# RWKV stage: a next tile's projections, norms, scans and key rates placed in the solving stretch, further preparation between the hops, decayed keys on VectorE

## The chip, the cores and the metric

The kernel runs on one core of one Trainium2 chip. The metric is the device time of a whole execution in microseconds (us), here the median of three runs. The change touches one function, `rwkv`, which takes about a fifth of that time (some 680 to 1680 us of the profiled execution).

## What is computed

The reference is a block with a state-space branch, an RWKV branch and a mixture of experts, followed by a second block. What matters here is the RWKV branch. For each head of 64 channels and each of two directions:

```python
w_raw = (p['rw_w0'] + jnp.einsum('blde,def->bldf', jnp.tanh(xw), p['rw_w2'])).astype(F32)
decay = jnp.exp(-jnp.exp(-jax.nn.softplus(-w_raw) - 0.5))
a = jax.nn.sigmoid(p['rw_a0'] + jnp.einsum('blde,def->bldf', xa, p['rw_a2']))
kk = kk * lax.rsqrt(jnp.maximum(jnp.sum(kk * kk, axis=-1, keepdims=True), 1e-12))
k_eff = k[:, :, None] * (1 + (a - 1) * p['rw_ka'])
...
sa = jnp.einsum('bhvk,bhk->bhv', s, -kk_t)
s = s * w_t[:, :, None, :] + sa[..., None] * (kk_t * a_t)[:, :, None, :] + v_t[..., None] * k_t[:, :, None, :]
```

The outputs of both directions are added, normalised by head (mean, variance), and combined with a bonus term and a gate.

## The kernel before

**Tiles and chunks.** `rwkv` works through eight tiles of 128 channels (two heads), `for i in range(TILES)`. A tile has 768 tokens in six chunks of 128 (four of the sequence, two of the context) and two directions d. The engines run separate programs tied by semaphores, and each engine works strictly in the order written out by hand: PE (`block.tensor`), VectorE (`dve`), ScalarE (`act`), GpSimd (`pool`) and SyncE (`sp`, which issues the DMAs). There is no planner.

**A tile in order.** (1) `prepare`: PE multiplies the decay and rate projections (`lora(0)`, `lora(1)`, L520) and the sums of squares of the keys (L562). ScalarE turns them into `sig`, `aa` (sigmoids, L444 and L448) and `rstd` (a table load, Relu, Ln, Exp, L449 to L457), and into the decays `up` and `down` (L460, L461). VectorE sums the decays along each chunk (`tensor_tensor_scan`, L303), centres them (L306), makes key rates (`keff`, L309, L312), the unit key `kk` (L315), the removal keys `bm` (L318), and the decayed operands `ar`, `bm` (L326 to L334, `ops_ready`). GpSimd makes the decayed keys `km` (L220), then writes identities into `work` (L224). (2) `transposes` (L586, 14 of them, banks 4 and 5, evicted by ScalarE in `evict_transposed`) and `products` (L600), masked by VectorE (`mask_products`, L344 and L348). (3) Seven doubling levels of a triangular inverse: `left` (L622), `right` (L639, L642), `update` on VectorE (L352), `copy_t` on ScalarE. (4) The solving stretch: `solve` (L671) in banks 0 and 1, ScalarE's copy of it (L506), `apply` (L687 to L697) in banks 2 to 5 and Y, and VectorE's `post` (L378 to L383), 12 of them, chunk by chunk and direction by direction.

**From one tile to the next.** The state travels in four hops (`hops`): VectorE scales (L268), PE multiplies with the state in bank HOP (L527), VectorE adds (L273), drains, and PE may start the next. Then PE forms the `outputs` (L535), ScalarE copies them (L426), PE centres (`centred`, L540), ScalarE squares (L430), PE sums (`variance`, L544), ScalarE takes Ln and Exp (`y_rstd`, L434, L436), and VectorE finishes with `readout` during the masks of the next tile. In the kernel before, hops and outputs of tile i-1 are interleaved on PE and ScalarE with the projections, norms and decays of tile i, and on VectorE all four hops come first, then `prepare`.

**Buffers.** PSUM has eight banks of 512 columns. Bank HOP holds hops, centred outputs and bonus, bank Y the outputs. `rw_halves` (`aa`, `keff`) is also the scratch of the doubling levels; `wu` of the solving stretch shares its memory with `bm` and `km`.

## Time and profile before

| | us |
|---|---|
| median of three runs | 5180.09 (5174.33 to 5189.05) |
| the profiled execution | 5175.71 |
| its span, first to last instruction | 5173.9 |

| engine | busy us in the span | share |
|---|---|---|
| PE, matmul | 4418.7 | 85% |
| PE, weight load | 3432.9 | 66% |
| VectorE | 2559.6 | 49% |
| ScalarE | 1586.9 | 31% |
| GpSimd | 537.7 | 10% |

The shares are of the whole kernel, in which `rwkv` is one stage. They say nothing of this stage's limits. These are read from its own timelines, row by row: a row has the start of an instruction (or of some merged, xcount) from the start of the span, its time, engine, line of the kernel, operation, what it writes and reads, its shape, and in brackets how long its engine had been idle and what ended that. PE is the matmul, PEld the weight load. An f32 matmul shows as two passes. In merged rows the time runs from the first start to the last end. "128*64" or "64*128" ahead of the shape is the part of the array, rows by columns, that a matmul uses.

### The profile page before, as it was taken

The page shows a single profiled execution, that of the slowest core. Times are in us where ns is not written, and L with a number is a line of the kernel's source. Part 1 is how long each engine was busy: PE and PEld are TensorE (multiplying, and loading weights), DVE is VectorE, ACT ScalarE, POOL GpSimd, SP SyncE. Part 2 cuts the span into 40 slices and gives each one's busy share as a digit, 9 for nine tenths or more (in the row PEclk, how much of TensorE's full clock was granted, in tenths as well). Part 3 has the DMA queues.
Part 4 walks back from the last instruction along what each step waited for, and adds up shares of the span by engine and source line. Part 5 has one row for each costly group of instructions (what it writes and reads, how often), then busy time and mean ns, then how long its engine had stood idle before and what let it go on. Part 6 is the DMA issues. An engine that isn't in the chain of part 4 may idle for free. (4 is left out here: it accounts for less than half of the span.)

```text
span 5173.9 us, 87972 instructions
## 1 busy us (share of the span) xinstructions
PE 4418.7 (85%) x38358; PEld 3432.9 (66%) x38358; DVE 2559.6 (49%) x3641; ACT 1586.9 (31%) x2492; POOL 537.7 (10%) x480
## 2 busy tenths in 40 slices
PE   7999968888888578795988787788999899787999
PEld 5888847777777355573333274467888787676787
DVE  3556666666676666443111224654443222575553
ACT  3222223333332454432000124433222212663332
POOL 0000021111110356100000002310000000000000
PEclk8999979999999689896999898899999999898999
DMA  6656710000000111425999621021222233112232
GB/s 236 236 196 220 271 61 23 14 14 14 14 6 6 51 53 33 155 83 211 393 411 410 268 97 33 18 101 52 66 63 76 66 108 125 63 62 82 86 98 94
DMA packets 165710, 604.18 MB, mean 117 GB/s; under 512 B 24192, under 2 KB 37376, under 8 KB 139984
## 3 DMA queue, kind: packets, MB, share of 16 engines
q1 hardware_dynamic: 152096, 538.78, 29.2%
q0 software_dynamic: 13232, 59.77, 2.9%
q8 instruction: 304, 4.98, 0.4%
q14 instruction: 78, 0.64, 0.0%
HBM read 527.03 MB, written 71.46 MB: 116 GB/s over the span
## 5 line engine op out<-in xcount | busy, mean ns | idle before, releaser
L1932 PE MATMUL f_acc<-f_a_lo,f_w_hi 128*128 128x512 f32 x4048 | 1029.6, 357 | 64.3 <-DVE f_a_lo L2154 30.5
L1932 PEld LDWEIGHTS f_acc<-f_a_lo,f_w_hi 128*128 128x128 f32 x4048 | 667.2, 190 | 187.7 <-issue 42.0
L1932 PE MATMUL f_acc<-f_a_lo,f_w_lo 128*128 128x512 f32 x2288 | 687.9, 356 | 0.0
L1921 DVE TENSOR_TENSOR f_w_lo<-f_w_raw,f_w_hi 128x1024 fp32r<-128x1024 f32 (+1 forms) x176 | 228.4, 1298 | 542.2 <-ACT f_w_hi L1916 542.2
L1932 PEld LDWEIGHTS f_acc<-f_a_lo,f_w_lo 128*128 128x128 f32 x2288 | 378.0, 190 | 62.9
L1916 ACT CAST f_w_hi<-f_w_raw 128x1024 fp32r<-128x1024 f32 (+1 forms) x176 | 194.7, 1106 | 610.5 <-DMA f_w_raw<-in_ffn_w_up 217.3
L1932 PE MATMUL i_acc<-i_x_hi,i_w_hi 128*128 128x512 f32 (+1 forms) x1024 | 307.1, 355 | 13.8 <-DVE i_x_lo L2709 10.0
L352 DVE COPY_PREDICATED rw_work<-rw_mask_x,rw_big 128x512 f32<-128x512 uint8 x288 | 238.4, 880 | 158.4 <-PE rw_big L642 153.2
L1932 PE MATMUL i_acc<-i_x_lo,i_w_hi 128*128 128x512 f32 (+1 forms) x1024 | 306.1, 354 | 0.0
L1932 PE MATMUL i_acc<-i_x_hi,i_w_lo 128*128 128x512 f32 (+1 forms) x1024 | 305.8, 354 | 0.0
L642 PE MATMUL rw_big<-rw_work,rw_halves 128*64 128x64 f32 x4608 | 261.5, 222 | 1.9 <-issue 1.7
L2554 DVE CUSTOM_DVE_ANT_0 i_sums<-i_mod_rows,i_mod_vec 128x1024 f32<-128x1024 f32 x192 | 236.9, 1234 | 24.1
L639 PE MATMUL rw_big<-rw_halves,rw_work 128*64 128x64 f32 x3840 | 234.6, 222 | 2.0 <-issue 2.0
L642 PEld LDWEIGHTS rw_big<-rw_work,rw_halves 128*64 128x64 f32 x4608 | 229.0, 138 | 2.9 <-issue 2.7
L1336 PE MATMUL ex_big<-ex_w,ex_xe 128*64 128x512 f32 x1024 | 222.5, 592 | 0.7 <-ACT ex_xe L1380 0.7
L1921 DVE TENSOR_TENSOR i_w_lo<-i_w_raw,i_w_hi 128x1024 fp32r<-128x1024 f32 x84 | 102.9, 1225 | 207.8 <-ACT i_w_hi L1916 207.7
L639 PEld LDWEIGHTS rw_big<-rw_halves,rw_work 128*64 128x64 f32 x3840 | 203.5, 138 | 2.6 <-issue 2.3
L622 PE MATMUL rw_big<-rw_work,rw_mg 128*64 128x64 f32 x5376 | 190.6, 222 | 10.7 <-DVE rw_mg L348 7.0
L1932 PEld LDWEIGHTS i_acc<-i_x_hi,i_w_hi 128*128 128x128 f32 x1024 | 168.5, 189 | 45.1 <-issue 9.0
L1464 DVE TENSOR_TENSOR ex_sg<-ex_sg,ex_big 128x512 f32<-128x512 f32 x16 | 11.0, 688 | 364.5 <-ACT ex_sg L1389 364.5
L1932 PEld LDWEIGHTS i_acc<-i_x_hi,i_w_lo 128*128 128x128 f32 x1024 | 169.0, 189 | 27.3
L1932 PEld LDWEIGHTS i_acc<-i_x_lo,i_w_hi 128*128 128x128 f32 x1024 | 168.9, 189 | 27.1
(522 smaller groups left out, 8017.1 us busy)
## 6 DMA issues: line engine op xcount, KB each, us to landing
ex_w<-in_exp_w SPq DMA_DIRECT2D x192, 1024.0 KB, 10.8
i_mod_rows<-in_ada_rows SPq DMA_DIRECT2D x128, 512.0 KB, 4.7
f_w_raw<-in_ffn_w_up SPq DMA_DIRECT2D x88, 512.0 KB, 3.5
i_w_raw<-in_w_in_both SPq DMA_DIRECT2D x44, 512.0 KB, 3.6
f_w_raw<-in_ffn_w_down SPq DMA_DIRECT2D x32, 704.0 KB, 4.0
i_w_raw<-in_w_in_lat SPq DMA_DIRECT2D x40, 512.0 KB, 4.6
pt<-i_stage POOLq DMA_DIRECT2D x22, 768.0 KB, 6.1
f_w_raw<-in_hgrn_w_both SPq DMA_DIRECT2D x24, 512.0 KB, 3.5
```

Source lines behind the costliest of these rows:

```text
L352: return dve.copy_predicated(out, mask, data)
L622: last = pe.matmul(in_halves(T_BANK[n % 2], q, m, lv), mg[:, slot(BA, d, c, h), m[0]:m[1]], work_ap(xs_at + ((d * 6 + c) * 2 + h) * CH + ( ...
L639: pe.matmul(in_halves(X_BANK[n % 2], q, m, lv), work_ap(x_at + m[0], [[1, 64]]), t1_ap(n % 2, t_at + (d << lv), split(lv)), start=True, st ...
L642: last = pe.matmul(in_halves(XT_BANK[n % 2], q, m, lv), t1_ap(n % 2, t_at + m[0], [[1, 64]]), work_ap(x_at + ((1 - d) << lv), split(lv)), ...
L1336: last = pe.matmul(big[64 * half:64 * half + 64, 2 * par + m, :], xe[:, kh * KH + k, e * CAP:(e + 1) * CAP], w13[kh][:, m, half, k], start ...
L1464: dve.tensor_tensor(sg[:], sg[:], big[:, 2 * par, :], ALU.mult)
L1916: act.copy(self.view(self.w_hi, u), self.view(self.w_raw, u)).then_inc(self.hi_done, 1)
L1921: dve.tensor_tensor(self.view(self.w_lo, u), self.view(self.w_raw, u), self.view(self.w_hi, u).bitcast(F32), ALU.subtract).then_inc(self.r ...
L1932: op = pe.matmul(acc[:, a:b], part[:, k], xs[:, k0 + k, a:b], start=(first and k == 0 and part is w_hi and xs is x_hi), stop=(last and k = ...
L2554: last = dve.tensor_tensor_reduce(self.junk[:], self.slot[b % self.SLOTS][:], self.vec[:, v], 1.0, 0.0, ALU.mult, ALU.add, self.res[:, b, ...
```

## The change

The names used below are those of the diff.

- On PE the projections and norms of tile i+1 are cut into ten pieces (`piece`): eight projections (decay then rate, direction 0 then 1, 512 then 256 columns) and two norms. All go through bank HOP, one at a time. They are placed in the solving stretch of tile i, one after each `solve` and one after each `apply`.
- ScalarE evicts each (`evict_piece`) behind its copies of the solutions; the table load, Ln and Exp of the norm (`key_norms`) and the decays (`decays`) follow after the stretch.
- On VectorE `early` places scans, centring and key rates of tile i+1 behind the posts of tile i. `late` puts unit key, two removals and one decayed key between the halves of the four hops, and the rest after them. The wait for the outputs (`y_ready`) moves to just before the first write of `ar[..., 1]`.
- The decayed keys move from GpSimd to VectorE.
- On PE the two transposes of the values come between the hops, and `outputs`, `centred` and `variance` come ahead of the transposes of the operands. On ScalarE `y_copy`, `y_square` and `y_rstd` come together, ahead of the eviction of transpose 2.
- Tile 0's pieces run ahead of its loop, the last tile has none after it.

The diff, cut to its core:

```diff
+        N_PIECES = 10
+        LORA_PIECES = [(m, d, a, b) for m in range(2) for d in range(2) for a, b, _ in PIECES]
...
-                    pool.wait_ge(keff_done, i + 1)
-                    for d in range(2):
-                        pool.wait_ge(decays_done, 2 * i + d + 1)
-                        pool.tensor_tensor(km[:, d], chunks(keff[:, d]), key_decay(d), ALU.mult).then_inc(km_done, 1)
-                    pool.drain()
...
+                def hop(i, n, between=None):
...
+                    if between is not None:
+                        between()
+                    dve.drain()
+                    dve.wait_ge(hop_ready, 4 * i + n)
...
+                def running(i, d):
+                    dve.wait_ge(piece_done, N_PIECES * i + 2 * d + 2)
+                    dve.tensor_tensor_scan(run[:, d].rearrange("p c n -> p (c n)"), keep[:], sig[:, d].rearrange("p c n -> p (c n)"), 0.0, ALU.mult, ALU.add)
+
+                def centred_run(i, d):
+                    dve.drain()
+                    dve.tensor_tensor(sig[:, d], run[:, d], run[:, d, :, 64:65].to_broadcast([P, 6, CH + 1]), ALU.subtract).then_inc(run_ready, 1)
+
+                def key_rate(i, d):
+                    dve.wait_ge(piece_done, N_PIECES * i + 2 * d + 6)
+                    dve.tensor_scalar(keff[:, d], aa[:, d], par[:, i % 2, 11:12], col[:, i % 2, 7:8], ALU.mult, ALU.add)
+
+                def key_rated(d):
+                    if d == 0:
+                        dve.drain()
+                    dve.tensor_tensor(keff[:, d], keff[:, d], rk[:, 1], ALU.mult)
...
+                def early(i, k):
+                    if k == 0:
+                        pads()
+                    elif k in (3, 5):
+                        running(i, k == 5)
+                    elif k in (6, 7):
+                        centred_run(i, k - 6)
+                    elif k in (8, 9):
+                        key_rate(i, k - 8)
+                    elif k in (10, 11):
+                        key_rated(k - 10)
+
+                def unit_key(i):
+                    dve.wait_ge(rstd_done, i + 1)
+                    dve.scalar_tensor_tensor(kk[:], rk[:, 1], par[:, i % 2, 10:11], rstd[:], ALU.mult, ALU.mult)
+
+                def removal(d):
+                    dve.scalar_tensor_tensor(bm[:, d], chunks(kk[:]), -1.0, chunks(aa[:, d]), ALU.mult, ALU.mult)
+
+                def decayed_key(i, d):
+                    dve.wait_ge(decays_done, 2 * i + d + 1)
+                    dve.tensor_tensor(km[:, d], chunks(keff[:, d]), key_decay(d), ALU.mult)
+
+                def late(i):
+                    if i:
+                        hop(i - 1, 1, lambda: unit_key(i))
+                        hop(i - 1, 2, lambda: removal(0))
+                        hop(i - 1, 3, lambda: removal(1))
+                        hop(i - 1, 4, lambda: decayed_key(i, 0))
+                    else:
+                        unit_key(i)
+                        dve.drain()
+                        removal(0)
+                        removal(1)
+                        dve.drain()
+                        decayed_key(i, 0)
                     for d in range(2):
                         r_e = (up[:, 0, :, 1:], down[:, 1, :, 0:CH])[d]
                         a_e = (up[:, 0, :, 0:CH], down[:, 1, :, 1:])[d]
+                        if d:
+                            decayed_key(i, 1)
+                        dve.tensor_tensor(bm[:, d], bm[:, d], key_decay(d), ALU.mult)
                         dve.tensor_tensor(ar[:, d, :, 0], chunks(kk[:]), a_e, ALU.mult)
                         if d == 0:
                             dve.tensor_tensor(fac[:, 0, 0:3], up[:, 0, 0:3, CH], down[:, 0, 1:4, 0], ALU.mult)
                             dve.tensor_tensor(fac[:, 0, 4:5], up[:, 0, 4, CH:], down[:, 0, 5, 0:1], ALU.mult)
                             dve.tensor_tensor(fac[:, 0, 5:6], up[:, 0, 5, CH:], down[:, 0, 0, 0:1], ALU.mult)
+                            if i:
+                                dve.wait_ge(y_ready, i)
                         else:
                             dve.tensor_tensor(fac[:, 1, 1:6], down[:, 1, 1:6, 0], up[:, 1, 0:5, CH], ALU.mult)
+                        dve.tensor_tensor(ar[:, d, 0:4, 1], chunks(rk[:, 0, 0:LAT]), r_e[:, 0:4], ALU.mult).then_inc(ops_ready, 1)
...
-                    for c in range(6):
-                        for d in range(2):
-                            post(i, c, d)
+                    for k in range(12):
+                        post(i, k // 2, k % 2)
+                        if i + 1 < TILES:
+                            early(i + 1, k)
...
+                def evict_piece(i, k):
+                    act.wait_ge(piece_ready, N_PIECES * i + k + 1)
+                    if k >= 8:
+                        a, b, _ = PIECES[k - 8]
+                        act.activation(rstd[:, a:b], big[:, HOP, 0:b - a], ACT.Relu, bias=tiny[:, 0:1]).then_inc(piece_done, 1)
+                        return
+                    m, d, a, b = LORA_PIECES[k]
+                    out = chunks(aa[:, d, a:b]) if m else sig[:, d, a // CH:b // CH, 1:]
+                    act.activation(out, chunks(big[:, HOP, 0:b - a]), ACT.Sigmoid, bias=par[:, i % 2, 6 + 2 * m + d:7 + 2 * m + d]).then_inc(piece_done, 1)
+
+                def key_norms(i):
                     act.preload_act_table_set("natural_log_exp_and_others")
                     act.drain()
                     act.activation(rstd[:], rstd[:], ACT.Ln, bias=tiny[:, 2:3])
                     act.drain()
                     act.activation(rstd[:], rstd[:], ACT.Exp, scale=-0.5).then_inc(rstd_done, 1)
+
...
+                    key_norms(i)
+                    decays(i)
                     for k in range(14):
+                        if i and k == 2:
+                            y_copy(i - 1)
+                            y_square(i - 1)
+                            y_rstd(i - 1)
                         evict_transposed(i, k)
...
+                        if more and c:
+                            evict_piece(i + 1, 2 * c - 2)
+                            evict_piece(i + 1, 2 * c - 1)
...
+                def piece(i, k):
+                    if k == 0:
+                        pe.wait_ge(par_in, 64 * i + 64)
+                        if i > 1:
+                            pe.wait_ge(out_done, i - 1)
+                    else:
+                        pe.wait_ge(piece_done, N_PIECES * i + k)
+                    if k >= 8:
+                        a, b, _ = PIECES[k - 8]
+                        if k == 8:
+                            pe.wait_ge(sq_done, i + 1)
+                        pe.matmul(big[:, HOP, 0:b - a], blockones[:], rstd[:, a:b], start=True, stop=True).then_inc(piece_ready, 1)
+                        return
+                    m, d, a, b = LORA_PIECES[k]
+                    rows = slice(64 * d, 64 * d + 64)
+                    pe.matmul(big[:, HOP, 0:b - a], lora_w[rows, i % 2, m], small[rows, m, a:b], start=True, stop=True).then_inc(piece_ready, 1)
...
+                    if i:
+                        pe.wait_ge(wu_copied, 6 * i)
+                        pe.wait_ge(post_done, 12 * i)
+                        hop(i - 1, 1)
+                        transposes(i, 0)
+                        hop(i - 1, 2)
+                        transposes(i, 1)
+                        hop(i - 1, 3)
+                        hop(i - 1, 4)
+                        outputs(i - 1)
+                        centred(i - 1)
+                        variance(i - 1)
+                    else:
...
                         if c < 5:
                             solve(i, c + 1)
+                        if i + 1 < TILES and c < 5:
+                            piece(i + 1, 2 * c)
                         apply(i, c)
+                        if i + 1 < TILES and c < 5:
+                            piece(i + 1, 2 * c + 1)
```

## Rows read from the trace of the kernel before

**Rows 1.** Timeline of VectorE, passages into tiles 1 and 7: start us, us, instructions, [idle before].
```profile
811.15 0.62 DVE L268 SCALAR_TENSOR_TENSOR rw_sf<-rw_st,rw_fac,rw_g 128x128 f32<-128x128 f32 x2
...
842.86 2.48 DVE L344 TENSOR_TENSOR rw_mg<-rw_big,rw_mask_g 128x512 f32<-128x512 f32 x4 [3.97 <-PE rw_big L600]
...
1539.75 0.35 DVE L268 SCALAR_TENSOR_TENSOR rw_sf<-rw_st,rw_fac,rw_g 128x128 f32<-128x128 f32 x1
...
1570.74 2.48 DVE L344 TENSOR_TENSOR rw_mg<-rw_big,rw_mask_g 128x512 f32<-128x512 f32 x4 [3.25 <-PE rw_big L600]
```

**Rows 2.** Timeline of VectorE, last posts of tile 0.
```profile
808.95 0.35 DVE L383 SCALAR_TENSOR_TENSOR rw_st<-rw_big,rw_fac,rw_blockones 128x128 f32<-128x128 f32 x1 [0.56 <-PE rw_big L697]
...
810.25 0.29 DVE L378 TENSOR_TENSOR rw_mt<-rw_big,rw_blockones 128x128 f32<-128x128 f32 x1
```

**Rows 3.** Timeline of PE, first passage and tile 0's products.
```profile
736.28 1.17 PE L600 MATMUL rw_big<-rw_ar,rw_bk 64*128 64x128 f32 x16
737.37 0.33 PE L586 MATMUL rw_big<-rw_ident,rw_ar 128*128 128x128 f32 x1
...
813.25 1.46 PE L562 MATMUL rw_big<-rw_rstd,rw_blockones 128*128 128x512 f32 x4
814.54 0.61 PE L527 MATMUL rw_big<-rw_st,rw_mt 128*128 128x128 f32 x4
...
816.52 1.56 PE L520 MATMUL rw_big<-rw_small,rw_lora_w 64*128 64x512 f32 x8
818.01 0.71 PE L527 MATMUL rw_big<-rw_st,rw_mt 128*128 128x128 f32 x4
```

**Rows 4.** Timelines of VectorE and GpSimd, first passage; L318 over all tiles (ns min/median/max).
```profile
819.67 3.43 DVE L303 TENSOR_TENSOR_SCAN rw_work<-rw_keep,rw_work 128x774 f32<-128x774 f32 x2
...
824.94 1.27 DVE L309 TENSOR_SCALAR rw_halves<-rw_halves,rw_par,rw_col 128x768 f32<-128x768 f32 x2
826.28 1.83 DVE L312 TENSOR_TENSOR rw_halves<-rw_halves,rw_rk 128x768 f32<-128x768 f32 x2
...
829.12 4.57 DVE L318 SCALAR_TENSOR_TENSOR rw_bk<-rw_kk,rw_halves 128x768 f32<-128x768 f32 x2
...
828.19 4.68 POOL L220 TENSOR_TENSOR rw_bk<-rw_halves,rw_work 128x768 f32<-128x768 f32 x2 [90.61 <-DVE rw_halves L312]
...
L318 DVE SCALAR_TENSOR_TENSOR rw_bk<-rw_kk,rw_halves x16: 959/2304/2427, 710.7 to 1559.9; 128x768 f32<-128x768 f32 x16
```

**Rows 5.** Timeline of all engines after the last tile.
```profile
1660.13 0.62 DVE L268 SCALAR_TENSOR_TENSOR rw_sf<-rw_st,rw_fac,rw_g 128x128 f32<-128x128 f32 x2
...
1661.58 0.61 DVE L268 SCALAR_TENSOR_TENSOR rw_sf<-rw_st,rw_fac,rw_g 128x128 f32<-128x128 f32 x2
...
1665.45 3.42 PE L535 MATMUL rw_big<-rw_ar,rw_st 128*128 128x128 f32 x16 [0.73 <-DVEq L274]
...
1673.28 0.63 ACT L436 ACTIVATE rw_yq<-rw_yq 128x512 f32<-128x512 f32 x1
```

**Rows 6.** Windows after the last tile: busy us (count) per engine, then PEclk, DMA.
```profile
1661.00:1662.00 1.00, 0.46 (x2) 0.46 (x3) 0.88 (x4) 0.00 (x0) 0.00 (x0) 0.77 0.09 16
...
1668.00:1669.00 1.00, 0.88 (x6) 0.69 (x5) 0.00 (x0) 0.09 (x1) 0.00 (x0) 0.82 0.00 0
```

**Rows 7.** Timeline of all engines, first evicted operand and first product of tile 1.
```profile
837.47 0.27 ACT L475 COPY rw_av<-rw_big 128x128 f32<-128x128 f32 x1 [6.36 <-PE rw_big L586]
...
841.07 2.60 PE L600 MATMUL rw_big<-rw_ar,rw_bk 64*128 64x256 f32 x16
```

**Rows 8.** Timelines of ScalarE, VectorE and PE in tile 0.
```profile
697.99 0.93 ACT L441 ACTIVATE rw_rstd<-rw_rk,rw_par 128x768 f32<-128x768 f32 x1 [6.99 <-DVE rw_val L260]
...
705.41 1.28 ACT L449 ACT_TABLE_LOAD   x1
...
709.56 1.02 DVE L315 SCALAR_TENSOR_TENSOR rw_kk<-rw_rk,rw_par,rw_rstd 128x768 f32<-128x768 f32 x1 [1.39 <-ACT rw_rstd L457]
...
722.55 2.13 PE L600 MATMUL rw_big<-rw_ar,rw_bk 64*128 64x256 f32 x16
```

More of the change, by code:

```diff
@@ L294, in readout, with pads @@
                         dve.tensor_tensor(outp[:], bank(Y), ys[:], ALU.mult).then_inc(out_done, 1)
[L296 to L297 removed]
+                def pads():
                     dve.memset(sig[:, :, :, 0:1], 0.0)
                     dve.drain()
[L300 to L323 removed]
@@ L389, in _ @@
                     shift_step(0, k)
+                dve.drain()
+                for k in range(12):
+                    early(0, k)
                 for i in range(TILES):
-                    if i:
-                        dve.drain()
-                        hops(i - 1)
-                    prepare(i)
+                    dve.drain()
+                    late(i)
                     for c in range(6):
@@ L409, in _ @@
                             shift_step(i + 1, n - 3)
-                    for c in range(6):
-                        for d in range(2):
-                            post(i, c, d)
+                    for k in range(12):
+                        post(i, k // 2, k % 2)
+                        if i + 1 < TILES:
+                            early(i + 1, k)
                 dve.drain()
-                hops(TILES - 1)
+                for n in range(1, 5):
+                    hop(TILES - 1, n)
                 for step in range(5):
@@ L502, in _ @@
                         copy_t(i, n)
-                    act.preload_act_table_set("sigmoid_and_others")
+                    more = i + 1 < TILES
+                    if more:
+                        act.preload_act_table_set("sigmoid_and_others")
+                        key_squares(i + 1)
                     for c in range(6):
@@ L514, in _ @@
                 HALF = ((0, 64), (64, 128))
-                def lora(m, i, ready):
-                    for a, b, _ in PIECES:
-                        for d in range(2):
-                            rows = slice(64 * d, 64 * d + 64)
-                            last = pe.matmul(flat[:, 1024 * d + a:1024 * d + b], lora_w[rows, i % 2, m], small[rows, m, a:b], start=True, stop=True)
-                    last.then_inc(ready, 1)
+                def piece(i, k):
[14 more added lines that the diff above has]
+                    pe.matmul(big[:, HOP, 0:b - a], lora_w[rows, i % 2, m], small[rows, m, a:b], start=True, stop=True).then_inc(piece_ready, 1)
                 def hop(i, n):
@@ L577, in transposes @@
                         pe.wait_ge(tr_copied, 14 * i + k - 1)
-                    else:
-                        pe.wait_ge(rstd_done, i + 1)
+                    elif k == 0 and i == 0:
+                        pe.wait_ge(shifted, 1)
                     if k < 2:
@@ L701, in _ @@
                 pe.wait_ge(edge_done, 1)
+                for k in range(N_PIECES):
+                    piece(0, k)
                 for i in range(TILES):
-                    prepare(i)
-                    for k in range(8):
-                        if k == 2:
-                            if i:
-                                variance(i - 1)
-                            pe.wait_ge(ops_ready, 2 * i + 1)
-                            pe.wait_ge(km_done, 2 * i + 1)
+                    if i:
[11 more added lines that the diff above has]
+                    else:
+                        transposes(i, 0)
+                        transposes(i, 1)
+                    pe.wait_ge(ops_ready, 2 * i + 1)
+                    for k in range(2, 8):
                         transposes(i, k)
                     pe.wait_ge(ops_ready, 2 * i + 2)
-                    pe.wait_ge(km_done, 2 * i + 2)
                     for c in range(6):
```

102 lines of the change are left out of this document (18 added, 84 removed).

## The prediction, made before the change was run

> **What bounds the kernel now.** Only the function rwkv is touched. The chain of waits that ended last belongs to another stage of the kernel, so I read rwkv's own stretch, 680 to 1680 us, in order of time: first the VectorE timeline, to find where a tile's work waits, then PE and ScalarE beside it. A tile takes 121.3 us (first mask of tile 1 at 842.86, of tile 7 at 1570.74, six tiles apart) [rows 1]. Most of that is the doubling levels (`left`, `right`, `update`), which the change leaves alone. What it works on is the passage from one tile to the next: from the first hop operation on VectorE (L268) to the first mask of the next tile (L344) 31.7 us pass in the first of the seven passages and 31.0 in the last [rows 1]. I use 31.4. In that passage VectorE works nearly without a gap (hops, scans, centring, key rates, unit key, removals, decayed operands [rows 1, 4]), and PE waits for the operands. Ahead of it lies the solving stretch (`solve`, `apply`, `post`), where it is the other way round: VectorE's idle time there is released by PE, as before post 8 at 808.95 [rows 2]. So the change moves VectorE's work to where VectorE has room, but PE's work to where PE has none. The question is which is more.
>
> **1. Projections and norms into the solving stretch (PE).** Ten pieces (five of 512 columns, five of 256) go between `solve` and `apply`. The two norm pieces, 768 columns, took 1.29 us as the old L562 group (813.25 to 814.54) [rows 3], so 512 columns cost 0.86 us, 256 cost 0.43, and one of the two passes that a matmul makes over 128 columns 0.107. The old projection groups did four matmuls in 1.49 us (816.52 to 818.01) [rows 3] because the two directions, on rows 0 to 63 and 64 to 127, ran beside each other; four matmuls one after the other would be 2 x 1.29 = 2.58. The new pieces take one direction at a time with an eviction between, so each pays in full: 5 x 1.29 = 6.45 us on PE, which has no cover, since every post of the chunk waits behind it.
> Each piece also changes the shape of the array: solve and apply work in 128x64 tiles, a projection in 64x128, a norm in 128x128. The rows show what a change costs: sixteen L600 of 128 columns on two row halves, 8 x 0.107 = 0.86 us of streaming, take 1.09 until the transposes behind them start (736.28 to 737.37), 0.23 over; the L520 group takes 1.49 against 1.28, 0.21 over [rows 3]; and from L562 to L527, where the shape stays, nothing is added (1.29 for 1.28). Ten pieces are 20 changes. Some of them may hide in the weight load, so the bounds are 0 and 20 x 0.23 = 4.6 us; I take 0.15 for one, 3.0 us, since the rows lie nearer to the upper bound than to nothing.
> The Trainium skill, TensorEngine Tiling (Array Packing), section Key Properties, says that changing the tiling mode, not just the tile, drains TensorE. It gives no time. The rows that change shape agree with it. By the rule none of the 20 changes is free, and the sum would go by the upper bound: 1.5 us a passage and some 11 us in all more than I forecast; by a reading in which the weight load hides them it would be rival A.
> Evictions: a piece may start when ScalarE has emptied the one bank (HOP). A ScalarE pass of 512 columns takes 0.63 us [rows 5]; an even piece is covered by `apply` (20 to 40 passes of 128 columns on two halves of the array, 1.1 to 2.1 us), an odd one (256 columns, so under 0.63) by the next `solve` (16 such passes, 0.86 us). I count no stall; without that cover it would be up to 0.6 us a piece, 6 us a tile.
>
> **2. Scans, centring and key rates into the posts (VectorE).** Two scans of 1.7 us, two subtractions and four key-rate operations [rows 4] go between the posts. PE needs post k only when it fills the same bank again for post k+4, and VectorE waited for PE before most posts, so scans and subtractions (some 5.3 us) cost nothing until post 8. From there on nothing is free. Post 8 came at 808.95 [rows 2]; now 6.0 us of pieces (all but the last) and 2.7 us of changes lie ahead of it. Behind it VectorE runs back to back: post 8 0.35, key rates 2 x 0.65, posts 9 and 10 2 x 0.5, products 2 x 0.9, post 11 and the drains 0.5: 5.0 us to the first hop operation (posts 10 and 11 with the drain were 810.25 to 811.15). Before, that distance was 811.15 - 808.95 = 2.2. So the first hop operation comes 6.0 + 2.7 + 5.0 - 2.2 = 11.5 us later than before (8.8 if the changes of shape are free, 13.0 if they cost all of 0.23). This is what the passage has to win back.
>
> **3. The passage itself.** A bare hop, as in the last tile where nothing lies between, takes 1.45 us (1660.13 to 1661.58) [rows 5]. Each now holds one preparation operation of 0.9 to 1.0 us (unit key, two removals, one decayed key), and VectorE is the longer side, so a hop takes 2.4 and PE's hop matmul hides under it even at half clock. The norm that the first needs is ready: after the last eviction come a table load, Ln and Exp. From the table load at 705.41 to the unit key at 709.56 it was 4.15 us with the 0.9 us eviction in it [rows 8], so about 3.2, against the 4 us or so that VectorE still works. Four hops: outputs start 9.4 us after the first hop operation.
> GpSimd no longer multiplies keys. It ran beside the removals (4.68 us from 828.19) and these took 4.57 us for two, 2.3 each, where the least of the 16 is 0.96 [rows 4]. The gain on VectorE is 2.6 us, the two decayed keys cost it 1.9.
> After the last hop, ScalarE and PE do copy, centring, square, variance, Ln and Exp in one piece, since both queues now hold it ahead of transpose 2 and its eviction. Before, these ran in between and hid behind VectorE. The last tile shows the same chain with nothing between: outputs at 1665.45, Exp started at 1673.28 and 0.63 long: 8.46 us [rows 5]. The clock there fell to 1.2 GHz within 1661 to 1662, 4 us after the dense work, with hops alone on PE, and rose within 1668 to 1669, after 3.4 us of outputs [rows 6]. PE is as thinly used in the new hop stretch (a hop in 2.4 us, six transposes), so I expect the same, and 0.7 us more where the rise comes later (centring or variance at half clock).
> VectorE is not late here: behind the hops are 2.1 us to the wait for the outputs (which end 3.4 us after they start), 0.7, then 3.4 for the other direction, 17 us after the first hop operation; the y chain ends at 9.4 + 8.5 + 0.7 = 18.6. Then ScalarE evicts. Before, first eviction to first product took 837.47 to 841.07, 3.6 us, at 1.2 GHz, and 1.79 to the first mask [rows 1, 7]. With two transposes ready and at 2.4 GHz I take 3.0 and 1.2. Sum: 22.8 us from first hop operation to first mask against 31.4, a gain of 8.6. With the later start, a passage becomes 11.5 - 8.6 = 2.9 us longer; seven give +20.
>
> **4. Tile 0.** Its ten pieces go through the one bank with nothing beside them. The square is at 697.99 [rows 8], the evictions start 0.9 later, and each pair costs 1.3 us of matmul at 2.4 GHz (2.6 at 1.2) and about 1.3 of evictions and waits: 2.6 to 3.9 us, the first matmul being done already. The tenth is evicted at 712 to 716.5, the norm done 3.2 later, 715.3 to 719.7, against 709.56. From there to the first product it took 13.0 us (to 722.55) [rows 8], now 11.2 without the contention. So 4 to 8 us are lost; I take 6.5. The tail after the last tile stays as it is, since hops and readout there are unchanged. DMA issues don't move: SP waits for the same shifts and readouts. GpSimd's identity copies still start at the second operand, ahead of the masks.
>
> **Sum.** +20 + 6.5 = +26. The profiled execution took 5175.71 us, span 5173.9 within it, and would take 5202; it stands 4.4 below the median of the runs, 5180.09, so the median would be 5206.
>
> **Rivals.**
> A. The changes of array shape are free, hidden in the weight loads. For it: weights of the next piece can load early. Against: both rows. Then the start is 8.8 late, a passage 0.2 longer, total +1 + 6.5: 5188.
> B. Not slower, by the clock: free shapes, and the transposes of the values between the hops keep PE at 2.4 GHz through the passage. It decides if the granted clock stays 1.00 until the outputs. They then take 2.0 instead of 3.4, and the 0.7 falls away too: 2.1 less a passage, (0.2 - 2.1) x 7 + 4 = -9 with tile 0 at its low end: 5171. Against: in the last tile bare hops lost the clock [rows 6].
> C. The single bank or the y chain is worse: all changes cost 0.23 and the clock stays at 1.2 GHz to the first product (centring, variance and transposes 2.0 more). (0.2 + 4.2 + 2.0) x 7 = 45, tile 0 at its upper end 8: 5233. For it: both rows of shape changes. Against: in the last tile the clock was back after the outputs [rows 6].
> D. The preparation operations cost nothing between the hops, because VectorE waits there for PE longer than I count (hop matmuls at half clock), and the changed shapes are half hidden: 4 us less a passage than forecast, (2.9 - 4) x 7 + 6.5 = -1: 5179. A gain of over 0.3% needs 6 us a passage less than forecast, of which I find no row.
>
> **Numbers.** 0.3% (15.5 us) is about what a measurement can tell from no change. Forecast (5193 to 5225) 0.55, A 0.15, B 0.09, C 0.09, D 0.07, something that I don't see and that gains 0.05. Faster by over 0.3% comes from the last, from B at its end and a part of D: 0.10. Within: A, most of B and D, the lower edge of the forecast: 0.27. Slower: 0.63. Range 5174 to 5229: from just above B to near C, leaving 2 in 10 out. It carries the shape changes (0 to 4.6 us a tile, -19 to +11) and the clock (-15 to +14).
>
> **What would show it.** Step 1: the last group of `apply` 6.45 us later after the first `solve` than now, plus a gap around each piece. Step 2: the first hop operation 11 to 12 us later after the first `solve` than now. Step 3: removals at 1.0 us; hop cycles 2.4; outputs at half clock; no transpose of operands before the variance ends; 22 to 23 us from hop to mask. Step 4: first product of tile 0 at 727 to 731. The prediction is wrong if PE's gaps at the pieces are nil, if evictions stall PE, or if hop to mask is below 19 us.

## The result and the profile after

The changed kernel took 5208.61 us (median of six runs, 5200.90 to 5226.51) against 5177.56 for the kernel before in the same comparison (six runs, 5166.71 to 5189.05): a ratio of 1.0061, interval 1.0042 to 1.0079. It is slower by some 0.6%, as forecast (5206). The profiled execution took 5206.06 us, span 5204.3, against 5175.71 and 5173.9.

I cut the stage at instructions that both kernels have and take each length from the timelines: the square of the keys on ScalarE, the first mask of each tile, the first `solve` matmul on PE, the first hop operation on VectorE, and the last write of `rw_outp`.

| stretch | before, us | after, us | difference |
|---|---|---|---|
| tile 0: square to first mask | 25.88 | 38.18 | +12.30 |
| first mask to first `solve`, sum of eight | 590.14 | 586.09 | -4.05 |
| first `solve` to first hop operation, sum of eight | 125.00 | 207.63 | +82.63 |
| first hop operation to first mask, sum of seven | 219.62 | 168.39 | -51.23 |
| last first hop operation to last `rw_outp` | 20.95 | 19.02 | -1.93 |
| the stage | 981.6 | 1019.3 | +37.7 |
| the rest of the kernel | 4192.3 | 4185.0 | -7.3 |

The third line is 15.6 against 27.4 to 27.7 us in each of the seven tiles that have pieces. The fourth is 31.4 against 25.13, 25.03, 25.05, 25.29, 21.57, 21.46 and 24.86.

**The solving stretch on PE**, tile 0, the old [rows 2, 3] in their new surroundings. Timeline rows: start, us, engine, line, operation, xcount, then idle time before in brackets.

```profile
806.98 0.28 PE L705 MATMUL rw_big<-rw_av,rw_work 128*64 128x128 f32 x1
...
817.33 1.09 PE L705 MATMUL rw_big<-rw_av,rw_work 128*64 128x128 f32 x16
818.35 1.12 PE L577 MATMUL rw_big<-rw_small,rw_lora_w 64*128 64x512 f32 x2
819.40 0.44 PE L721 MATMUL rw_big<-rw_bkt,rw_bk 128*64 128x128 f32 x4
...
831.62 0.39 PE L731 MATMUL rw_big<-rw_bk,rw_bkt 128*64 128x128 f32 x4
```

No row of PE in this stretch has idle time ahead of it (the view shows 0.15 us and more), and in all seven tiles each eviction had ended at least 0.44 us before the next piece began, so no eviction stalls PE. The sixteen `solve` passes stream 0.86 us and hold the engine 1.02; the piece streams 0.86 and holds it 1.05. So each change of shape costs 0.16 to 0.19. In the kernel before, where `apply` follows without a change of shape, the same sixteen passes held PE 0.87 us:

```profile
801.96 1.04 PE L671 MATMUL rw_big<-rw_av,rw_work 128*64 128x128 f32 x16
802.83 0.39 PE L687 MATMUL rw_big<-rw_bkt,rw_bk 128*64 128x128 f32 x4
```

**The end of the stretch and the hops on VectorE**:

```profile
829.53 0.35 DVE L415 SCALAR_TENSOR_TENSOR rw_st<-rw_big,rw_fac,rw_blockones 128x128 f32<-128x128 f32 x1 [1.32 <-PE rw_big L731]
...
834.42 0.61 DVE L264 SCALAR_TENSOR_TENSOR rw_sf<-rw_st,rw_fac,rw_g 128x128 f32<-128x128 f32 x2
834.96 1.01 DVE L329 SCALAR_TENSOR_TENSOR rw_kk<-rw_rk,rw_par,rw_rstd 128x768 f32<-128x768 f32 x1
836.04 0.61 DVE L271 SCALAR_TENSOR_TENSOR rw_st<-rw_big,rw_fac,rw_sf 128x128 f32<-128x128 f32 x2
836.77 0.61 DVE L264 SCALAR_TENSOR_TENSOR rw_sf<-rw_st,rw_fac,rw_g 128x128 f32<-128x128 f32 x2
837.30 0.95 DVE L332 SCALAR_TENSOR_TENSOR rw_bk<-rw_kk,rw_halves 128x768 f32<-128x768 f32 x1
...
859.55 2.48 DVE L376 TENSOR_TENSOR rw_mg<-rw_big,rw_mask_g 128x512 f32<-128x512 f32 x4 [8.16 <-PE rw_big L634]
```

Post 8 is the last that PE releases (829.53); from there VectorE runs without a gap to the first hop operation. The removal key now takes 0.95 us, not 2.3 [rows 4]. The last row is the point: VectorE, which used to set the passage, now stands idle for 8.16 us before the mask.

**What it waits for**, PE and ScalarE in the same passage:

```profile
843.59 3.78 PE L593 MATMUL rw_big<-rw_ar,rw_st 128*128 128x128 f32 x16 [1.07 <-DVEq L272]
848.04 2.07 PE L598 MATMUL rw_big<-rw_ys,rw_centre 128*128 128x512 f32 x2 [0.68 <-ACT rw_ys L461]
850.80 2.07 PE L602 MATMUL rw_big<-rw_yq,rw_blockones 128*128 128x512 f32 x2 [0.69 <-ACT rw_yq L465]
852.67 0.42 PE L622 MATMUL rw_big<-rw_ident,rw_ar 128*128 128x128 f32 x1
...
857.78 2.58 PE L634 MATMUL rw_big<-rw_ar,rw_bk 64*128 64x256 f32 x16
...
853.67 0.63 ACT L471 ACTIVATE rw_yq<-rw_yq 128x512 f32<-128x512 f32 x1
854.20 0.25 ACT L509 COPY rw_av<-rw_big 128x128 f32<-128x128 f32 x1
```

Outputs, centring, square, variance, Ln and Exp run as one chain, and only then is the first operand evicted (854.20). Centring and variance take 2.07 us. The windows (busy us and count of PE, PEld, VectorE, ScalarE, GpSimd; granted clock as a share of 2.4 GHz; DMA share, GB/s) say why; first this passage, then that into tile 5:

```profile
832.00:834.00 2.00, 0.42 (x6) 0.45 (x5) 1.91 (x4) 1.86 (x3) 0.00 (x0) 1.00 0.00 0
834.00:836.00 2.00, 0.70 (x7) 0.46 (x5) 1.89 (x4) 2.00 (x4) 0.00 (x0) 0.78 0.00 0
...
856.00:858.00 2.00, 2.00 (x10) 1.22 (x10) 0.00 (x0) 1.45 (x6) 1.40 (x2) 0.50 0.04 8
858.00:860.00 2.00, 2.00 (x16) 1.68 (x16) 0.45 (x1) 0.43 (x2) 0.00 (x0) 0.75 0.00 0
...
1353.00:1357.00 4.00, 2.64 (x10) 1.62 (x10) 2.73 (x4) 1.18 (x2) 0.00 (x0) 0.88 0.00 0
1357.00:1361.00 4.00, 2.56 (x15) 1.43 (x15) 1.25 (x3) 2.85 (x10) 2.68 (x3) 1.00 0.01 2
```

With hops and six short transposes alone on PE, the clock falls to 1.2 GHz within 834 to 836. In this passage it comes back with the products (858 to 860), in that into tile 5 at the end of the outputs. With the same instructions, the one takes 25.1 us and the other 21.6.

**Tile 0**, ScalarE's evictions and the unit key they lead to:

```profile
699.08 0.67 ACT L486 ACTIVATE rw_work<-rw_big,rw_par 128x512 f32<-128x512 f32 x1
701.05 0.47 ACT L486 ACTIVATE rw_work<-rw_big,rw_par 128x256 f32<-128x256 f32 x1 [1.31 <-PE rw_big L577]
703.69 0.69 ACT L486 ACTIVATE rw_work<-rw_big,rw_par 128x512 f32<-128x512 f32 x1 [2.16 <-PE rw_big L577]
...
723.31 1.02 DVE L329 SCALAR_TENSOR_TENSOR rw_kk<-rw_rk,rw_par,rw_rstd 128x768 f32<-128x768 f32 x1 [5.28 <-ACT rw_rstd L493]
```

### The profile page after: what moved, and what is told of

Read it like the earlier page. It is cut to its first block and busy times, and to the rows that moved or that the text cites. A ratio compares the mean times of both kernels' runs of the same rounds, so it can differ in the third digit from the quotient of the medians.

```text
span 5204.3 us, 87989 instructions
## 1 busy us (share of the span) xinstructions
PE 4477.8 (86%) x38358; PEld 3448.5 (66%) x38358; DVE 2550.4 (49%) x3657; ACT 1597.8 (31%) x2530; POOL 499.3 (10%) x464
## 5 line engine op out<-in xcount | busy, mean ns | idle before, releaser
L1981 PE MATMUL i_acc<-i_x_hi,i_w_hi 128*128 128x512 f32 (+1 forms) x1024 | 306.7, 355 | 13.8 <-DVE i_x_lo L2758 11.3
L2603 DVE CUSTOM_DVE_ANT_0 i_sums<-i_mod_rows,i_mod_vec 128x1024 f32<-128x1024 f32 x192 | 236.9, 1234 | 24.1
L1981 PEld LDWEIGHTS i_acc<-i_x_lo,i_w_hi 128*128 128x128 f32 x1024 | 168.6, 189 | 27.2
```

The costliest lines, as they stand in the source:

```text
L1981: op = pe.matmul(acc[:, a:b], part[:, k], xs[:, k0 + k, a:b], start=(first and k == 0 and part is w_hi and xs is x_hi), stop=(last and k = ...
L2603: last = dve.tensor_tensor_reduce(self.junk[:], self.slot[b % self.SLOTS][:], self.vec[:, v], 1.0, 0.0, ALU.mult, ALU.add, self.res[:, b, ...
```

## The experiments

All but the last two start from the changed kernel. Stretches are measured as in the table. The rest of the kernel, which no edit touches, differed by up to 29 us between profiled executions (4185 to 4214), so the stage decides what an edit did and the ratio whether it shows.

**1. The end of the chain later.** Square, variance, Ln and Exp of the outputs go behind the operands' transposes; copy and centring stay.

```diff
                         if i and k == 2:
                             y_copy(i - 1)
+                        elif i and k == 8:
                             y_square(i - 1)
+                        elif i and k == 9:
                             y_rstd(i - 1)
...
                         centred(i - 1)
-                        variance(i - 1)
...
                         transposes(i, 8 + c)
+                        if i and c == 0:
+                            variance(i - 1)
```

> The changed kernel with one part of the order moved: ScalarE squares and takes Ln and Exp of the outputs (y_square, y_rstd) behind the evictions of transposes 7 and 8 instead of ahead of transpose 2, and PE sums them (variance) behind the products of chunk 0. Theory (the serial y chain holds the transposes back): the first transpose of operands comes 0.7 us after the outputs' end instead of 5.3, and from the first hop operation to the first mask it takes 20 us in place of the 25.1 of five of the changed kernel's passages; total 28 to 35 us less than the changed kernel, about level with the kernel before. Rival (what leaves the chain comes back in the masks, since variance and Ln/Exp now stand before the products of chunk 1 and VectorE waits for them in readout): first hop operation to first mask 20, but first mask to first solve 3 to 5 us longer, total within 10 us of the changed kernel.

Measured: 5191.82 us, ratio 1.0033 (1.0022 to 1.0043); the stage 994.4 us. The passages take 20.4 to 20.8 or, three of them, 18.6 to 18.9 us: 19.8 in the mean against 24.1, 30 us in seven. ScalarE evicts the first operand right behind PE, and Exp comes after the first product:

```profile
846.32 0.42 PE L624 MATMUL rw_big<-rw_ident,rw_ar 128*128 128x128 f32 x1
...
847.20 0.27 ACT L509 COPY rw_av<-rw_big 128x128 f32<-128x128 f32 x1 [2.80 <-PE rw_big L624]
...
850.09 2.00 PE L636 MATMUL rw_big<-rw_ar,rw_bk 64*128 64x256 f32 x16
...
854.22 0.63 ACT L471 ACTIVATE rw_yq<-rw_yq 128x512 f32<-128x512 f32 x1
```

So the chain of the outputs did set the passage, and holding it in one piece cost 4.5 us where the clock stayed low and 2.8 where it came back early. (The difference of the means, 4.3, also holds one more passage with an early clock, three for two.) The rival is out: the levels took 1.4 us more in all, not 3 to 5 in each tile. The stage kept 25 of the 30 us, since the last tile's tail, which the edit doesn't touch, took 4 more. The ratio fell by only 0.0028, some 15 us, where I expected 28 to 35.

**2. The clock kept up.** Spare matmuls on a free bank between the hops, nothing else.

```diff
+                def fill(count):
+                    for _ in range(count):
+                        pe.matmul(big[:, 0, 0:CH], blockones[:], ident[:], start=True, stop=True)
...
                         transposes(i, 0)
+                        fill(4)
                         hop(i - 1, 2)
                         transposes(i, 1)
+                        fill(5)
                         hop(i - 1, 3)
+                        fill(6)
                         hop(i - 1, 4)
+                        fill(6)
                         outputs(i - 1)
```

> The changed kernel plus 4, 5, 6 and 6 spare 128x128 matmuls on PE behind the four hops, into a free bank, read by nobody. Theory (the passage pays for PE's fall to 1.2 GHz): the granted clock stays 1.00, outputs take 2.0 instead of 3.8 us, centring and variance 1.1 instead of 2.1 each; first hop operation to first mask 20.5 to 21.5 us in place of 25.1; total 22 to 30 us less. Rival (ScalarE and VectorE set the passage and the clock only fills waits): the clock stays up and the passage shortens by under 1 us. Second rival: the spare matmuls come before the next hop matmul and hold it up, 1 to 2 us longer.

Measured: 5194.58 us, ratio 1.0024 (1.0008 to 1.0039). Six passages take 20.0 us each and one 21.1, the stage 991.3. The window and the rows in the place of those above:

```profile
840.00:850.00 10.00, 8.62 (x66) 7.42 (x64) 9.41 (x22) 1.72 (x4) 0.00 (x0) 1.00 0.01 2
...
846.54 2.05 PE L597 MATMUL rw_big<-rw_ar,rw_st 128*128 128x128 f32 x16 [0.23 <-DVEq L272]
849.26 1.12 PE L602 MATMUL rw_big<-rw_ys,rw_centre 128*128 128x512 f32 x2 [0.68 <-ACT rw_ys L461]
851.08 1.12 PE L606 MATMUL rw_big<-rw_yq,rw_blockones 128*128 128x512 f32 x2 [0.69 <-ACT rw_yq L465]
```

Outputs 2.05 for 3.78, centring and variance 1.12 for 2.07: added work shortens the passage by 5.0 us against the long passages and 1.5 against the two short ones. The stage gained 28 us, the ratio shows some 19 of them (I expected 22 to 30). The clock is a cost of this order of work. Even here it isn't safe: in the passage of 21.1 us it fell during the last transposes and came back in the products, which took 3.51 us for 2.00.

```profile
1463.00:1464.00 1.00, 1.00 (x8) 0.83 (x6) 0.02 (x1) 0.00 (x0) 1.00 (x2) 0.50 0.00 0
```

**3. Tile 0's pieces in banks of their own.** Only tile 0 is changed; eight banks are free there. (Its first transposes now wait for the last eviction.)

```diff
+        piece_bank = lambda i, k: HOP if i else k % 8
...
-                    else:
+                    elif i:
                         pe.wait_ge(piece_done, N_PIECES * i + k)
+                    elif k >= 8:
+                        pe.wait_ge(piece_done, k - 7)
```

> The changed kernel with tile 0's ten pieces in eight different banks, so that none waits for an eviction. Theory (the single bank costs tile 0 its 12.5 us): first mask of tile 0 at 724 to 726 us instead of 736.4, nothing else moves, total 11 to 12 us less. Rival (ten evictions on ScalarE and the table load set it): first mask at 730 or later.

Measured once: 5209.73 us; the stage 1001.6 us, 17.7 shorter, of which tile 0 gives 15.4 (22.75 us from square to mask against 38.18) where I expected 11 to 12. Of the rest, passages in which the clock came back earlier gave 9.2 (22.8 us in the mean), and the last tile's tail took 4.6 more, the levels 2.3 more; the edit touches none of these. The time of the execution doesn't show the 17.7, since the rest of the kernel took 21 us more in it; the stretch itself is clear. Waiting for the one bank cost all that tile 0 lost: without it, tile 0 is 3.1 us shorter than in the kernel before. Of these, 1.9 lie between the unit key and the first transpose of operands (8.45 us before, 6.57 here), where GpSimd had slowed VectorE, and 1.0 ahead of the unit key.

**4. The norm pieces without a change of shape.** Each goes as two matmuls on the two column halves, the shape that `solve` and `apply` use.

```diff
-                        pe.matmul(big[:, HOP, 0:b - a], blockones[:], rstd[:, a:b], start=True, stop=True).then_inc(piece_ready, 1)
+                        for m in HALF:
+                            last = pe.matmul(big[m[0]:m[1], HOP, 0:b - a], blockones[:, m[0]:m[1]], rstd[:, a:b], start=True, stop=True)
+                        last.then_inc(piece_ready, 1)
```

> The changed kernel with the two norm pieces done as two 128x64 halves, the same shape of the array as solve and apply, with the same streaming time. Theory (changes of shape drain PE): the norm pieces cost 0.86 to 0.9 and 0.43 to 0.5 us from the end of the matmuls before them to the next ones, in place of 1.2 and 0.75, and first solve to first hop operation falls from 27.4 to 26.8 us. Rival (the gap belongs to any single piece, by its weight load): 1.2 and 0.75 stay, 27.4 stays.

Measured once: 5204.92 us. First `solve` to first hop operation is 26.8 to 27.2 us against 27.4 to 27.7, 0.54 less in the mean of seven tiles:

```profile
827.80 1.09 PE L707 MATMUL rw_big<-rw_av,rw_work 128*64 128x128 f32 x16
828.72 1.03 PE L574 MATMUL rw_big<-rw_rstd,rw_blockones 128*64 128x512 f32 x4
829.58 0.39 PE L731 MATMUL rw_big<-rw_vt,rw_bkt 128*64 128x128 f32 x4
```

The piece now holds PE 0.86 us, its bare streaming time. Four changes of shape fewer and 0.54 us less: 0.14 for one, measured by itself. The halves also make each weight load half as wide, but a full-width load behind matmuls of its own shape added nothing either (1.29 us for 1.28, L562 in [rows 3]), so the change of shape is what the two cases leave. The passages again lie between 21.6 and 25.5 us.

**5. The four edits together.** Experiments 1 to 4 in one kernel.

> The changed kernel with four edits together: squares, variance, Ln and Exp of the outputs behind the transposes (e_ylate), spare matmuls behind the hops (e_warm), tile 0's pieces in eight banks (e_tile0), norm pieces in 128x64 halves (e_norm). Theory (the four costs stand in series and add up): first solve to first hop operation 26.9 us, from there to the first mask 16.7 (outputs end at 11.3, first transpose at 12.0, second direction's operands at 15.3, mask 1.3 later), so a passage with its solving stretch takes 43.5 against 47.0 before the change and 52.5 after it, and the total is 25 to 30 us below the kernel before, ratio 0.994 to 0.996. Rival (the y chain, once late, comes back in the masks, or the freed time goes to another wait): the masks and levels grow by over 1 us a tile and the ratio stays between 0.998 and 1.002.

Measured: 5166.20 us (12 runs), before 5179.18 (21 runs), ratio 0.9971 (0.9959 to 0.9983). All seven passages take 17.25 to 17.27 us, and the stage 956.7 us, 25 shorter than before. The new order is then ahead of the old, by 2.9 us in a passage (it loses 11.2 at the start and wins 14.1) and 2.4 in tile 0. The stage came as expected (the passage 17.3 for 16.7), but the median is only 13 us below the kernel before, not 25 to 30, and the ratio misses the 0.994 to 0.996. The levels took 3 us more in all than in the changed kernel, under the 1 us a tile of the rival. As in experiments 1 and 2 the runs show less than the stage gained, and no run shows where the rest went. Before the mask VectorE waits 2.03 us where it waited 8.16:

```profile
843.59 0.68 DVE L367 TENSOR_TENSOR rw_ar<-rw_rk,rw_work 128x512 f32<-128x512 f32 x1
846.30 2.48 DVE L377 TENSOR_TENSOR rw_mg<-rw_big,rw_mask_g 128x512 f32<-128x512 f32 x4 [2.03 <-PE rw_big L646]
```

**6. Decayed keys back on GpSimd**, in the changed kernel. The rival to the gain of 2.6 us on the removals is that the move gives nothing, since two decayed keys cost VectorE 1.9.

```diff
+                    pool.wait_ge(keff_done, i + 1)
+                    for d in range(2):
+                        pool.wait_ge(decays_done, 2 * i + d + 1)
+                        pool.tensor_tensor(km[:, d], chunks(keff[:, d]), key_decay(d), ALU.mult).then_inc(km_done, 1)
+                    pool.drain()
...
-                    dve.tensor_tensor(km[:, d], chunks(keff[:, d]), key_decay(d), ALU.mult)
```

> The changed kernel with the decayed keys back on GpSimd, nothing in their place between the halves of the fourth hop. Theory (contention for SBUF): GpSimd works from about 1.5 to 6.5 us after the first hop operation and meets both removals, which take 2.3 us instead of 0.95; with 0.95 less in the fourth hop, the outputs start 1.5 to 2 us later than the 9.2 of the changed kernel, stage 10 to 14 us longer at like clock. Rival (no contention): outputs start at 8.3 instead of 9.2 us after the first hop operation, stage 6 us shorter.

Measured once: 5244.36 us; the stage is 1035.6 us, 16.3 longer, of it 13.7 in the seven passages (2.0 each, with five long and two short ones as before). Outputs start 11.0 us after the first hop operation for 9.2, as the theory had it, but by another operation: in the passages GpSimd's two multiplications meet the second hop, not the removals:

```profile
840.52 3.31 POOL L223 TENSOR_TENSOR rw_bk<-rw_halves,rw_work 128x768 f32<-128x768 f32 x2 [86.31 <-ACT rw_work L506]
...
840.46 0.61 DVE L277 SCALAR_TENSOR_TENSOR rw_st<-rw_big,rw_fac,rw_sf 128x128 f32<-128x128 f32 x2
841.19 2.80 DVE L270 SCALAR_TENSOR_TENSOR rw_sf<-rw_st,rw_fac,rw_g 128x128 f32<-128x128 f32 x2
843.91 0.94 DVE L340 SCALAR_TENSOR_TENSOR rw_bk<-rw_kk,rw_halves 128x768 f32<-128x768 f32 x1
```

The L270 pair that takes 0.61 us elsewhere takes 2.80 and ends with GpSimd (843.99 and 843.83); the removal behind it is back at 0.94. The L277 pair, which reads PSUM (`rw_big`) for one of its operands, runs beside GpSimd too and isn't slowed, in any of the seven passages. The second hop grows by 2.19 us, and the fourth, without its decayed key, gives 0.33 back: together 1.86. So what suffers is a VectorE operation with all its operands in SBUF that starts while GpSimd multiplies, wherever it stands.

Who starts first matters. In the kernel before, the unit key, all in SBUF too, starts 0.17 us ahead of GpSimd in all seven passages and takes its usual 1.01 beside it:

```profile
828.02 1.01 DVE L315 SCALAR_TENSOR_TENSOR rw_kk<-rw_rk,rw_par,rw_rstd 128x768 f32<-128x768 f32 x1
```

In tile 0 the first removal starts 0.50 ahead and takes 0.96. Every operation that was slowed, 32 in the two kernels, ended a fixed time after a GpSimd multiplication did: 0.81 to 0.82 us for 768 columns, 0.15 for 128. That is as if it had waited for the end of GpSimd's multiplication and only then run, and not as if both had run at a lower rate. GpSimd's pair is longer as well where it meets such operations of 768 columns: 4.68 us [rows 4], here 3.31.

**7. Decayed keys on VectorE alone, in the kernel before.** One part of the change by itself.

```diff
-                        pool.tensor_tensor(km[:, d], chunks(keff[:, d]), key_decay(d), ALU.mult).then_inc(km_done, 1)
...
+                        dve.tensor_tensor(km[:, d], chunks(keff[:, d]), key_decay(d), ALU.mult)
                         dve.tensor_tensor(ar[:, d, :, 0], chunks(kk[:]), a_e, ALU.mult)
```

> The kernel before with one part of the change alone: the decayed keys on VectorE, at the head of each direction's decayed operands. Theory (GpSimd's multiply slows VectorE's removals, 2.3 us each instead of 0.96): removals at 0.96 us, 2.6 less, two decayed keys 1.8 more, of which the second stands behind the first direction's operands; first mask 0.8 us earlier in each tile, total 4 to 8 us less than the kernel before, ratio 0.998 to 0.9995. Rival (the removals are slow by themselves or by ScalarE, GpSimd was free help): removals stay at 2.3 us and each tile is 1.0 to 1.8 us longer, total 8 to 14 us more.

Measured: 5164.43 us, ratio 0.9974 (0.9963 to 0.9986). This is more than the 4 to 8 us that I expected. The sixteen removals over all tiles (ns min/median/max; [rows 4] had 959/2304/2427):

```profile
L311 DVE SCALAR_TENSOR_TENSOR rw_bk<-rw_kk,rw_halves x16: 951/956/959, 712.8 to 1548.9; 128x768 f32<-128x768 f32 x16
```

A passage is 29.3 us in the mean, 2.1 less than before, tile 0 is 2.1 shorter, and the stage 967.8, 13.8 shorter. The removals with their drain took 4.71 us in the first passage (829.12 to 833.83), now 1.97. On paper both decayed keys go off this gain. In fact only the first does (0.88): the first transpose of operands, which PE needs next, waits for one direction alone, and the second key runs while PE transposes. 2.74 - 0.88 = 1.86, and the first transpose comes 1.88 us earlier after the first hop operation (25.38 to 23.50); before, then here:

```profile
836.53 0.48 PE L586 MATMUL rw_big<-rw_ident,rw_ar 128*128 128x128 f32 x1 [7.59 <-DVE rw_bk L334]
...
835.08 0.48 PE L580 MATMUL rw_big<-rw_ident,rw_ar 128*128 128x128 f32 x1 [6.06 <-DVE rw_bk L328]
```

**8. The same with the clock kept up**, in the old order: 18 spare matmuls behind the variance, where PE waited for VectorE.

```diff
                             if i:
                                 variance(i - 1)
+                            pe.wait_ge(aa_done, 2 * i + 2)
+                            for _ in range(18 if i else 15):
+                                pe.matmul(big[:, 0, 0:CH], blockones[:], ident[:], start=True, stop=True)
                             pe.wait_ge(ops_ready, 2 * i + 1)
```

> The kernel before with the decayed keys on VectorE (as the run that moved them alone) and 18 spare matmuls of 128 columns (15 in tile 0) on PE between the variance and the operands' transposes, where PE waited some 6 us for VectorE (828.5 to 835.1 in that run). It asks what the clock is worth in the old order, and whether the old order with these two edits is ahead of the new order with all its mends. If the clock is what makes the last part of the passage long: the granted clock is back at 1.00 before the first transpose of operands; the six transposes groups from there and the first product take 4.5 and 2.1 us instead of 4.5 and 2.8 where ScalarE sets the pace, and the mask starts 5 to 6 us after the first transpose instead of 6.5; a passage becomes 0.7 to 1.5 us shorter, 28.0 to 28.6 us, the stage 6 to 12 us shorter than with the keys alone, ratio to before 0.995 to 0.9965. Rival: the passage of the old order is set by VectorE and ScalarE alone: no change in the passage, ratio 0.997 to 0.998. Other rival: the spare matmuls run over the time at which the operands are ready, and the passage is longer by up to 1 us.

Measured: 5155.95 us (6 runs), before 5181.24 (11 runs), ratio 0.9955 (0.9941 to 0.9969), the lowest of all, though the interval overlaps those of experiments 5 and 7. Six passages take 28.0 us, one 29.0 (its clock fell to 1.2 GHz during the transposes), 1.2 less in the mean than in experiment 7; the stage takes 957.7. In experiment 7 the products stood at 2.81 us in the first passage; here the spare matmuls (merged in the first row, 36 passes) bring the clock back before the transposes:

```profile
825.54 6.21 PE L704 MATMUL rw_big<-rw_ident,rw_blockones 128*128 128x128 f32 x36
831.58 0.27 PE L580 MATMUL rw_big<-rw_ident,rw_ar 128*128 128x128 f32 x1
...
834.80 2.00 PE L594 MATMUL rw_big<-rw_ar,rw_bk 64*128 64x256 f32 x16
```

The stage is as short as with experiment 5 (956.7) with hardly any change of order. Whether this kernel's total is really lower (ratio 0.9955 for 0.9971) isn't shown, as the intervals overlap, and the stage doesn't explain it: in the profiled executions the rest took 4190 us here and 4214 there. Why is open.

## Why the prediction was right, point by point

**Part 1, the pieces on PE.** Right. From the first `solve` to the last group of `apply` it was 14.76 us (795.49 to 810.25) and is 24.64 (806.98 to 831.62): 9.88 longer, 6.45 of streaming and 3.43 for 20 changes of shape, 0.17 each where I took 0.15. No eviction stalls PE. Rival A (changes free, 5188) is out, by these rows and by experiment 4. By the rule of the Trainium skill on changes of the tiling mode (TensorEngine Tiling (Array Packing), section Key Properties), none of the 20 is free; the trace agrees. The upper bound of 0.23 that I set beside the rule was too high.

**Part 2, the start of the hops.** Right: post 8 comes 9.1 us later after the first `solve` (forecast 8.7), then 4.9 to the first hop operation (5.0) where it was 2.2. Together 11.8 for 11.5.

**Part 3, the passage.** Right in its mechanism, with two sizes off that partly cancel. Outputs start 9.2 us after the first hop operation (forecast 9.4), hops cycle at 2.28 to 2.35, removals take 0.95, and no operand is evicted before Exp has started. Where the clock came back with the end of the outputs, as forecast, a passage took 21.5 us, 1.3 less than the 22.8 forecast: the 0.7 for a late rise wasn't needed, and from the first operand to the product it was 2.67 (1359.18 to 1361.85), not 3.0. Where it stayed at 1.2 GHz up to the products, it took 25.1. This happened in five of seven passages, so the clock part of rival C, to which I had given 0.09 with the rest of C, was in most passages what happened. The step that was mis-sized is the reading of the last tile's clock [rows 6] as the rule for a passage: I had one passage of its kind and no measure of its spread. The mean gain was 7.3 us, not 8.6, and seven passages became 31 us longer, not 20.

**Part 4, tile 0.** Mis-sized: +12.3 us against a forecast of 6.5 and an upper bound of 8. A pair of pieces took 4.63 us (the two 512-column evictions 699.08 and 703.69 start 4.61 apart); I had at most 3.9. The matmuls of a pair took 2.6 us at 1.2 GHz as counted, but evictions and the waits around them 2.0, not 1.3. Behind the norm all was as counted: 11.1 us from unit key to first product (734.42), 11.2 forecast.

**The sum.** The stage grew by 37.7 us where I said 26. That the total fits to 3 us (5208.6 for 5206; against the kernel before, +31 for +26) is partly luck. The passages cost 11 more than forecast and tile 0 cost 6 more, while the stretch from first mask to first `solve` took 4 less in sum, the last tile's tail 1.9 less with its clock up, and the rest of the kernel 7 less in this pair of profiles. The last three are of the size by which executions differ among themselves.

**Rivals.** B (clock up by itself) is out in all seven passages (outputs took 3.5 to 3.8 us), though experiment 2 shows what it would be worth: 27 us with spare matmuls. D asked for preparation at no cost between the hops; a hop cycle of 2.3 us against 1.45 bare [rows 5] says it costs what VectorE needs.

## What to carry to other kernels

Before work is moved off the engine that sets a stretch, the chain that comes second should be laid out with its own order: here the outputs' chain, held in one piece ahead of the evictions, cost 2.8 to 4.5 us a passage, and the price of the move where the work went (projections that stream without a partner, changes of array shape) was paid in full. Where PE is thinly used between dense stretches, the granted clock should be read in every passage, and a few spare matmuls are worth a try. A change of several parts should be taken apart: one of them alone, the keys on VectorE, made the kernel before 0.26% faster, while all of them together made it 0.6% slower.

## What the runs showed of the hardware that I had not expected

The clock is not a function of the instructions alone. The last tile runs the same hops and outputs in both kernels; in the kernel before its hops lost the clock and the outputs took 3.42 us [rows 5, 6], after they kept it:

```profile
1702.88 0.71 PE L585 MATMUL rw_big<-rw_st,rw_mt 128*128 128x128 f32 x4 [0.73 <-DVEq L272]
1704.43 2.05 PE L593 MATMUL rw_big<-rw_ar,rw_st 128*128 128x128 f32 x16 [0.84 <-DVEq L272]
```

And GpSimd's multiplications stretched a pair of VectorE operations from 0.61 to 2.80 us (experiment 6), though the two engines share no tile there, while a pair that reads PSUM passed beside them at its usual 0.61, and so did an operation that had started first. In the kernel before the end of this overlap was worth 2.1 us a passage (experiment 7), and the move of the keys that ended it is the only part of the change that was run by itself. Whether another part would pay alone, no run shows.
